# Sample-group attention in a hybrid decoder step: q broadcast by a matmul instead of a DMA, and the values' matmul with its operands swapped

**Profiler page.** One profiled execution on the slowest core, in us unless ns is written; L12 is line 12 of the kernel. 1 busy time (PEld: TensorE's weight loads), 2 busy tenths in 40 slices (PEclk: granted clock), 3 DMA queues, 4 the chain that ended last, 5 costly groups with the idle time before them and its releaser, 6 DMA issues.

```text
span 1257.3 us, 16967 instructions
## 1 busy us (share of the span) xinstructions
PE 1141.1 (91%) x6776; PEld 905.4 (72%) x6776; DVE 845.0 (67%) x1149; ACT 666.0 (53%) x832; POOL 107.5 (9%) x126
## 2 busy tenths in 40 slices
PE   5899999999899989997399999999999999999820
PEld 4899999999677658886267777777777777777510
DVE  6214434331577747776588888888898888888529
ACT  6212231111267753331367777777777777777513
POOL 0003110021000000000111111111111111111000
PEclk9999999999999999998599999999999999999965
DMA  8115435141211042001879999999999999999346
GB/s 252 36 51 170 137 96 197 48 127 59 85 52 41 1 143 90 40 34 66 328 278 388 391 391 393 397 393 390 388 399 388 393 387 389 398 392 387 110 162 267
DMA packets 76256, 287.18 MB, mean 228 GB/s; under 512 B 8240, under 2 KB 32944, under 8 KB 51600
## 3 DMA queue, kind: packets, MB, share of 16 engines
q1 hardware_dynamic: 64496, 250.33, 52.1%
q0 software_dynamic: 11680, 35.75, 8.7%
HBM read 264.87 MB, written 25.32 MB: 231 GB/s over the span
## 4 chain that ended last, share of the span: by engine, by line
PE 88%; DVE 4%; DMA 3%; ACT 3%; issue 1%; SPq 0%; POOLq 0%; ACTq 0%; DVEq 0%
PE psum L934 10%; PE psum L932 10%; PE psum L933 9%; PE psum L677 8%; PE psum L679 7%; PE psum L678 7%; PE psum L961 5%; PE psum L962 5%; PE psum L963 5%; PE psum L832 3%; PE psum L753 3%; PE psum L768 3%; PE psum L834 3%; PE psum L833 3%; PE psum L791 2%; PE psum L922 2%
## 5 line engine op out<-in xcount | busy, mean ns | idle before, releaser
L677 PE MATMUL psum<-h_hi,w_hi 128*128 128x344 f32 x576 | 187.3, 325 | 4.1 <-DVE h_lo L1362 4.1
L679 PE MATMUL psum<-h_hi,w_lo 128*128 128x344 f32 x576 | 185.5, 322 | 0.0
L678 PE MATMUL psum<-h_lo,w_hi 128*128 128x344 f32 x576 | 185.5, 322 | 0.0
L1712 DVE TENSOR_TENSOR w_down_lo<-w_down,w_down_hi 128x2048 fp32r<-128x2048 f32 x64 | 143.8, 2288 | 54.2 <-ACT w_down_hi L1203 54.2
L1712 DVE TENSOR_TENSOR w_gate_lo<-w_gate,w_gate_hi 128x2048 fp32r<-128x2048 f32 x64 | 143.8, 2288 | 20.2 <-ACT w_gate_hi L1203 20.2
L1712 DVE TENSOR_TENSOR w_up_lo<-w_up,w_up_hi 128x2048 fp32r<-128x2048 f32 x64 | 143.8, 2288 | 3.0 <-ACT w_up_hi L1203 0.2
L1203 ACT CAST w_gate_hi<-w_gate 128x2048 fp32r<-128x2048 f32 x64 | 119.3, 1921 | 0.0
L1203 ACT CAST w_up_hi<-w_up 128x2048 fp32r<-128x2048 f32 x64 | 119.2, 1920 | 0.0
L1203 ACT CAST w_down_hi<-w_down 128x2048 fp32r<-128x2048 f32 x64 | 118.7, 1904 | 0.0
L677 PEld LDWEIGHTS psum<-h_hi,w_hi 128*128 128x128 f32 x576 | 109.6, 190 | 6.2 <-DVE h_lo L1362 4.7
L961 PE MATMUL psum<-w_down_hi,hT_hi 128*96 128x512 f32 x256 | 103.3, 403 | 7.8 <-DVE hT_lo L1732 7.8
(11 more groups left out here) (226 smaller groups left out, 1946.0 us busy)
## 6 DMA issues: line engine op xcount, KB each, us to landing
w_gate<-in_w_gate SPq DMA_DIRECT2D x64, 1024.0 KB, 10.4
w_up<-in_w_up SPq DMA_DIRECT2D x64, 1024.0 KB, 11.3
w_down<-in_w_down SPq DMA_DIRECT2D x64, 1024.0 KB, 11.0
w_raw<-in_w_in SPq DMA_DIRECT2D x24, 512.0 KB, 3.7
y_tile<-y_rows SPq DMA_DIRECT2D x16, 512.0 KB, 6.5
kv<-in_cache_k POOLq DMA_DIRECT2D x24, 256.0 KB, 3.8
kv<-in_cache_v POOLq DMA_DIRECT2D x24, 256.0 KB, 4.5
x_tile<-in_x_prompt SPq DMA_DIRECT2D x8, 512.0 KB, 5.5
```

What stands on the lines that cost most here:

```text
L677: mm(ps[:, 0:TC], wh[:, k, :], h_hi[:, k, cols], start=(k == 0), stop=False)
L678: mm(ps[:, 0:TC], wh[:, k, :], h_lo[:, k, cols], start=False, stop=False)
L679: ins = mm(ps[:, 0:TC], wl[:, k, :], h_hi[:, k, cols], start=False, stop=(k == KD - 1))
L1712: vec.tensor_tensor(dst[:, part, :], src[:, part, :], hi[:, part, :].bitcast(F32), ALU.subtract).then_inc(split, 1)
```

**Starting point.**

- median of 3 runs: 1257.97 us
- the profiled execution: 1259.14 us
- its span, first to last instruction: 1257.3 us
- mean granted TensorE clock: 0.959 of full speed
- TensorE matmul busy: 1141.1 us, 91%
- TensorE weight load busy: 905.4 us, 72%
- VectorE busy: 845.0 us, 67%
- ScalarE busy: 666.0 us, 53%
- POOL busy: 107.5 us, 9%
- chain that ended last: TensorE 88%, VectorE 4%, DMA 3%, ScalarE 3%

**Computes.**

```python
def _branch_sample(q, kk, vv, dil, w_buf):
    idx = (w_buf + jnp.arange(DS))[:, None] - dil * jnp.arange(WIN_KEYS + 1)[None, :]
    kg = jnp.take(kk, idx, axis=1)
    vg = jnp.take(vv, idx, axis=1)
    s = jnp.einsum('bjhd,bjihd->bjhi', q, kg) * (HEAD_DIM ** -0.5)
    m = s.max(-1)
    p = jnp.exp(s - m[..., None])
    l = p.sum(-1)
    acc = jnp.einsum('bjhi,bjihd->bjhd', p, vg)
    return m, l, acc
# attention = the three branches' acc, merged by their m and l
# layer: RMSNorm -> x @ w_in (1024 x 3072) -> q, k, v, conv inputs b, c, u
#   -> attention and short conv -> RMSNorm each -> @ w_out -> residual
#   -> RMSNorm -> routed experts (2 of 32 for each token) -> residual -> RMSNorm
```

**Patch.** Two things are changed.

1. The q row reaches all partitions by a matmul. `query_all_partitions(b)` multiplies the 8 q rows (8 partitions, 512 columns) with a 8 x 128 weight matrix whose every column is the unit vector of b. It stands on TensorE behind `proj` of tile 5 + b, writes PSUM bank 4 or 5, and from the third on waits until the scores of two samples earlier are done. VectorE's scores read q from that bank. The DRAM buffer, its write and the eight broadcast reads on POOL's queue are gone.
2. In the values' matmul the operands are swapped. The 128 x 128 cached values are the weights, and the sample's 8 columns of probabilities stream through; the result has channels on partitions already. All 8 heads' probabilities meet all channels, and the copy into qT picks the wanted ones. The token's own values are added once for all samples (4 matmuls at b = 0). VectorE's memset, ScalarE's copy and TensorE's 8 transposes are gone. The samples are spread otherwise: two behind tile 18, one behind each of tiles 19 to 22, two behind tile 23; and VectorE's eight copies into qT, with `s_attn`, stand behind its last tile.

```diff
@@ values_after(t)
-            return [2 * n, 2 * n + 1] if 0 <= n < NS // 2 else []
+            return [] if n < 0 else [0, 1] if n == 0 else [NS - 2, NS - 1] if n == 5 else [n + 1]
@@ tensor
+            def query_all_partitions(b):
+                if b == 0:
+                    wait_emptied(pe, number["rows", 0, 0])
+                if b >= 2:
+                    pe.wait_ge(scored, b - 1)
+                mm(bank(4 + b % 2), ident[0:NS, b:b + 1].broadcast_to([NS, P]), srow[:, 0, :],
+                   start=True, stop=True).then_inc(qb_ready, 1)
...
             def sample_values(b):
-                def out(m):
-                    return bank(4, 2)[32 * m:32 * m + 2, b * P:(b + 1) * P]
...
+                out = bank(4).rearrange("p (m c) -> p m c", m=8)
                 if b == 0:
                     pe.wait_ge(spT_copied, 1)
-                    pe.wait_ge(sval_clear, 1)
-                for m in range(MA):
-                    mm(out(m), sprobT[0:NS, 3, heads(m)], srow[:, 2, m * P:(m + 1) * P], start=True, stop=False)
+                    for m in range(MA):
+                        mm(out[:, m, :], srow[:, 2, m * P:(m + 1) * P], sprobT[0:NS, 3, :],
+                           start=(m == 0), stop=False, skip_group_check=True)
                 n = NS + b
                 pe.wait_ge(kv_in[n % 2], 48 * (n // 2 + 1))
                 for r in range(3):
                     for m in range(MA):
-                        ins = mm(out(m), sprobT[:, r, heads(m)], kv[:, n % 2, r * DA + m * P:r * DA + (m + 1) * P],
-                                 start=False, stop=(r == 2))
+                        ins = mm(out[:, m, b * H:(b + 1) * H], kv[:, n % 2, r * DA + m * P:r * DA + (m + 1) * P],
+                                 sprobT[:, r, b * H:(b + 1) * H], start=False, stop=(r == 2),
+                                 skip_group_check=True)
...
-                if t == VALUES_AT + NS // 2:
-                    sample_values_turned()
+                if SCORE_AT <= t < SCORE_AT + NS:
+                    query_all_partitions(t - SCORE_AT)
@@ scalar
-                if tiles.index((kind, i)) == VALUES_AT + NS // 2 - 1:
-                    act.wait_ge(spv_ready, 1)
-                    nc.scalar.copy(kv[:, 0, 0:NS * P], bank(4, 2)).then_inc(sval_copied, 1)
@@ vector
-                dve.wait_ge(qb_in[b % 2], 16 * (b // 2 + 1))
-                q = qb[b % 2]
+                dve.wait_ge(qb_ready, b + 1)
+                q = bank(4 + b % 2)
...
+            dve.wait_ge(spv_ready, 1)
+            out = bank(4).rearrange("p (m b h) -> p m b h", m=8, b=NS)
+            for m in range(MA):
+                for e in range(2):
+                    part = slice(e * DH, (e + 1) * DH)
+                    ins = vec.tensor_copy(qT[part, m, SEQ:NTOK], out[part, m, :, 2 * m + e])
+            ins.then_inc(s_attn, 1)
@@ gpsimd
-                if n == 0:
-                    wait_emptied(pool, number["rows", 0, 0])
-                    gp.dma_start(q_d, srow[:, 0, :]).then_inc(q_out, 16)
-                    pool.wait_ge(q_out, 16)
-                if n < NS:
-                    gp.dma_start(qb[n % 2], q_d[n, :].partition_broadcast(P)).then_inc(qb_in[n % 2], 16)
```

More of the change, by code:

```diff
@@ L165, in program @@
         kv = pack("kv", [2, len(DIL) * DA])
-        sval = kv[:, 0, 0:NS * P].rearrange("p (b c) -> p b c", b=NS)
-        qb = [at("q_row0", XRES + 4 * (MA * NTOK + NQ * DA), [DA]), pack("q_row1", [DA])]
-        sscore = at("sscore", XRES + 4 * (MA * NTOK + NQ * DA + DA), [len(DIL) + 1, NS * H])
+        sscore = pack("sscore", [len(DIL) + 1, NS * H])
         sprob = pack("sprob", [3 * P + NS])[0:64]
@@ L269, in program @@
         h2_d = nc.dram_tensor("h2_rows", [NTOK, D], F32, kind="Internal").ap()
-        q_d = nc.dram_tensor("q_rows", [NS, DA], F32, kind="Internal").ap()
         y_d = nc.dram_tensor("y_rows", [2 * NTOK, D], F32, kind="Internal").ap()
@@ L293, in program @@
         dve_emptied = sem("dve_emptied")
[L294 to L298, removed]
+        qb_ready = sem("qb_ready")
         scored = sem("scored")
@@ L698, in sample_values @@
             def sample_values(b):
-                def out(m):
-                    return bank(4, 2)[32 * m:32 * m + 2, b * P:(b + 1) * P]
-                def heads(m):
-                    return slice(b * H + 2 * m, b * H + 2 * m + 2)
+                out = bank(4).rearrange("p (m c) -> p m c", m=8)
                 if b == 0:
                     pe.wait_ge(spT_copied, 1)
-                    pe.wait_ge(sval_clear, 1)
-                for m in range(MA):
-                    mm(out(m), sprobT[0:NS, 3, heads(m)], srow[:, 2, m * P:(m + 1) * P], start=True, stop=False)
+                    for m in range(MA):
+                        mm(out[:, m, :], srow[:, 2, m * P:(m + 1) * P], sprobT[0:NS, 3, :],
+                           start=(m == 0), stop=False, skip_group_check=True)
                 n = NS + b
@@ L720, in sample_values @@
                     ins.then_inc(spv_ready, 1)
[L722 to L726, removed]
             for g, (kind, i, n) in enumerate(groups):
@@ L1396, in _ @@
                     own_scores()
[L1397 to L1405, removed]
                 if t == TURN_AT + 1:
```

**Outcome.** New time over old: 1.0242, so slower.

The changed kernel takes 1287.77 us in the median (1287.14 to 1288.76), the kernel before 1257.69 us (1256.50 to 1259.14): the ratio is 1.0242 with a 95% interval of 1.0227 to 1.0255, 30 us more. The forecast was 1280, the range 1273 to 1289. The direction was right and the time lies in the range, near its upper end: 22 of the 30 us were forecast.

What follows compares the result with a forecast made beforehand. The prediction took TensorE, without slack in the input projections, to bound the kernel. Its terms, -10.4 removed, +17.5 values, +9.1 queries and +5.9 at the stage's end, made +22.1 us: 1280, range 1273 to 1289.

Steps and rivals of the forecast that it cites:

- TensorE has no slack in the projections: Input projections: TensorE is busy 100.0 us out of 100, so time added or removed there is kernel time.
- What is taken from POOL, ScalarE and VectorE gives nothing: Projections: q's DMAs, ScalarE's copy and VectorE's memset lie beside TensorE's work; removing them buys nothing.
- Removed, 10.4 us: TensorE in the projections: four old value blocks, 9.5 us, and eight transposes, 0.88 us, go away.
- Query 1.14 us: Each of eight q broadcasts on TensorE: two passes, 0.86 us, plus 0.28 for switching partitions; 9.1 us for eight.
- A value record 0.11 us, set by the weight load and not by the columns: Swapped value matmuls on TensorE: each record takes 0.11 us because loading 128x128 fp32 weights sets the pace.
- let the load hide: Rival, new value matmuls: weight loads hide, records run at the old 0.037 us; +6.8 us, 1265; chance 6%.
- counted columns alone: Rival, 200 new value records: only streamed columns cost, 7 ns a record; -2.8 us, 1255; chance 3%.
- Values in tiles 18 to 22, 17.5 us: New value matmuls on TensorE: 6.5 us at tile 18 plus 11.0 at tiles 19 to 22.
- a rival with 20%: Clock falls in the new value blocks, at tile 18 and the end: about +5 us, 1285, up to 1289; 20%.
- The stage's end, 5.9 us: Behind the last projection: 48 value records, copies, then scores put the first masking at 338.1 instead of 332.13.
- Its own rows of the idle time and of the routing: Low-clock evidence: granted clock 0.58 over 334.5 to 338.0 after TensorE idled; L856 took 3.65 us at 598.5 against 1.71.

Runs made afterwards that it cites:

- the swap at its cheapest: Changed kernel with all eight samples' values spread over tiles 18 to 22, copies into qT behind tile 22, q by DMA as before: 1270.64 us, ratio 1.0100.
- the queries alone: Kernel before with only q broadcast by a matmul behind tiles 5 to 12, values as before: 1267.58 us, ratio 1.0081.
- the trace with a full clock: Changed kernel with each value matmul streaming 64 columns instead of 8; the profiled execution is one of the two quick of four runs: 1282.1, 1280.5, 1287.6, 1287.5 us.
- the values alone: Changed kernel with q brought by DMA as before, so only the values' swap, new places and copies at the end: 1279.23 us, ratio 1.0167.

**Why the forecast was right in its direction and short in its size.**

- **TensorE has no slack in the projections.** Right. Each part's cost was found again in the time: queries 10.0 us for 9.9 in the trace, the swap at its cheapest 12.3 for 12.1.
- **What is taken from POOL, ScalarE and VectorE gives nothing.** Right (the queries alone).
- **Removed, 10.4 us.** Right: before, tile 18's end to tile 23's is 67.0 us, five plain tiles of 11.33 and 10.3 more.
- **Query 1.14 us.** 1.25, so 9.9 instead of 9.1: what the two passes cost beyond their streaming was taken as 0.28 us and is 0.39. The part left out is the 0.1 between the two records.
- **A value record 0.11 us, set by the weight load and not by the columns.** Right: 24 records in 2.7 us with 8, 64 or 128 columns streamed, and 0.04 us a record where the weights are 8 columns wide. Both rivals that let the load hide or counted columns alone (1265, 1255) are out.
- **Values in tiles 18 to 22, 17.5 us.** This is the step that failed. It is 17.3 where the clock stays up and 23.6 in the changed kernel. The sum took every record at full clock, and the clock stood beside it as a rival with 20%. That rival had the mechanism, and its 1285, up to 1289, is nearer to 1287.8; but its price was too small as well. It took the fall at tile 18 for 3.5 us long at most, worth 1.7, where it is 10.3 us long and costs 4.9, and it had no second fall (1.5 behind tile 19).
- **The stage's end, 5.9 us.** The chain was right link by link (values, copies, scores, masking; the amask DMA hidden), and so was its length in the trace with a full clock, 9.0 against 9.3. With the low clock it is 11.4, and the first masking stands 8.1 us further behind the last projection than before (forecast 5.9).

What was within reach: the forecast said that no row showed such work at full clock for longer than 2 us, and then still took full clock as likeliest. Its own rows of the idle time and of the routing, both on the low side, were the only evidence of what light work does. (The Trainium skill, "TensorE: Matmul & The Clock Gate", section "What's actually happening", has throttled as the default and activity as what releases it. The traces agree in that the clock was back at 1.00 under the dense projections, from 282.6 us on in the changed kernel's. They add that the busy share of a profile did not tell the two cases apart: TensorE was busy 13.0 of 13.0 us where the clock was 0.61 in the mean with 8 columns, and 100.0 of 100.0 where it stayed at 1.00 with 128.)

**What to carry to other kernels.**

When the operands of a small matmul can be swapped, count the weight loads and their columns, not multiplications: in this kernel 2-column weights in four column strips with 128 columns streamed cost 0.037 us a record, while 128-column fp32 weights with 8 columns streamed cost 0.11 us and gained nothing from being streamed so few columns. Long runs of such matmuls can also lower TensorE's clock for the work behind them, as 48 or 56 records in a row did here; in pieces of 8 or 16 between dense matmuls they did not. Pieces of 24 are less safe: of the eight in two traces (the changed kernel and the values alone) one had a fall behind it. And a DMA or a wait that no saturated engine waits for costs nothing here: moving it onto that engine cost its full length there.

**What the runs showed of the hardware.**

- With eight streamed columns in a block of 56 records the granted clock fell to the lower level, with the queries beside it (0.61 in the mean of 269.6 to 282.6 us) and without (0.64 in 261.2 to 275.0), and the dense projections right behind the block still ran low (1.5 us beyond its own 9.9). With 64 columns the mean clock of the run was low in two runs of four, with 128 in none of four. Why 64 columns go either way was not settled.
- The same 8-column records in pieces of 8 or 16 between dense groups left the clock at 1.00 for 85.8 us.
- With 36 columns streamed, a record with 128 x 8 fp32 weights takes 0.04 us and one with 128 x 128 weights 0.11.
- An fp32 matmul 8 partitions deep with 512 columns costs 1.25 us between dense projections, of which 0.86 are its two passes, by the 0.43 of L753.
- VectorE's product with q in PSUM takes 0.678 us, with q in SBUF 0.683: no difference.
